# Gate groups of a fused decoder layer reordered around a third staging buffer, and the end of its convolution spread between memory-attention steps

## The diff under test

A third buffer for forget gates; one forget group moves ahead of the memory projections and the two memory gate groups now stand between the last forget groups (`GB` gives the buffer of each). The convolution's first block ends at step 110; its last 14 steps stand two by two behind the first seven memory steps. The layernorm's sums, statistics and reciprocals come three to four steps later; `U` and `US` move to the conv-gate projections, and the eight `ymt` transposes go two by two between those instead of all in one place. `FK` begins two steps later and ends with four instead of two in the last stretch.

```diff
-WGROUPS = [b0, a0, b1, a1, mq0, mk0, mq1, mk1, fg0, mv0, fg1, mv1, fg2, fg3, mg0, mg1, q0, q1, q2, q3, g0, g1]   # shortened
+WGROUPS = [b0, a0, b1, a1, fg0, mq0, mk0, mq1, mk1, mv0, fg1, mv1, mg0, fg2, mg1, fg3, q0, q1, q2, q3, g0, g1]   # shortened
-            gfs = [at(f"gfs_{i}", [128, NJ, GW], BF16, A_V + 4096 * i) for i in range(2)]
+            gfs = [at(f"gfs_{i}", [128, NJ, GW], BF16, (A_V, A_V + 4096, A_WK + 28672)[i]) for i in range(3)]
+            GB = (0, 1, 0, 2)
-            oslots += [("T", 10), ("T", 11), ("CV", 22, 124)]
+            oslots += [("T", 10), ("T", 11), ("CV", 22, 110)]
...
             for r in range(16):
                 put("q", 16 + r // 4, r // 2 % 2, r % 2)
                 oslots.append(("MP", r))
                 if r % 2 == 1 and r < 15:
                     oslots.append(("MS", r // 2 + 1))
-                if r == 4:
-                    oslots.append(("LS",))
-                if r in (5, 7):
+                if r < 7:
+                    oslots.append(("CV", 110 + 2 * r, 112 + 2 * r))
+                if r == 6:
+                    oslots.append(("RS",))
+                if r == 8:
+                    oslots += [("LA",), ("LS",)]
+                if r in (9, 11):
                     for qc in range(2):
-                        put("lm" if r == 5 else "lq", None, 0, qc)
-                if r in (9, 11):
-                    oslots.append(("SR", (r - 9) // 2))
-                if r == 8:
-                    oslots.append(("RS",))
+                        put("lm" if r == 9 else "lq", None, 0, qc)
+                if r in (13, 14):
+                    oslots.append(("SR", r - 13))
                 if r >= 12:
-                    oslots.append(("U", r - 12))
-                if r >= 10:
                     oslots.append(("FK", fk))
                     fk += 1
             for i in range(8):
-                if i == 1:
-                    for j in range(NJ):
+                if 1 <= i < 5:
+                    for j in (2 * i - 2, 2 * i - 1):
                         put("ymt", None, j, 0)
                 put("g", 20 + i // 4, i // 2 % 2, i % 2)
                 oslots.append(("FK", fk))
                 fk += 1
                 if i < 4:
-                    oslots.append(("US", i))
+                    oslots.append(("U", i))
+                if 1 <= i < 5:
+                    oslots.append(("US", i - 1))
             for i in range(8):
                 put("pw", None, i // 2, i % 2)
-                if i in (3, 7):
+                if i % 2 == 1:
                     oslots.append(("FK", fk))
                     fk += 1
...
-                            if gi >= 2 and t == 0:
-                                e.wait_ge(d_gsp[gi % 2], 16)
-                            inst = e.activation(out=gfs[gi % 2][:, t, :], in_=pm_[:, 0:GW], func=AF.Silu)
+                            if gi == 2 and t == 0:
+                                e.wait_ge(d_gsp[0], 16)
+                            inst = e.activation(out=gfs[GB[gi]][:, t, :], in_=pm_[:, 0:GW], func=AF.Silu)
...
                     elif slot[0] == "CV":
...
                         conv(slot[1], slot[2])
-                        if slot[2] == 124:
-                            for ct in range(1, 4):
-                                ... (the three additions into mean)
+                    elif slot[0] == "LA":
+                        e.wait_ge(d_gsp[2], 16)
+                        for ct in range(1, 4):
+                            ... (the same three additions into mean)
```

More of the change, by code:

```diff
@@ L29 @@
 GW = 256
-WGROUPS = [("b", 0), ("a", 0), ("b", 1), ("a", 1), ("mq", 0), ("mk", 0), ("mq", 1), ("mk", 1), ("fg", 0), ("mv", 0), ("fg", 1), ("mv", 1),
-           ("fg", 2), ("fg", 3), ("mg", 0), ("mg", 1), ("q", 0), ("q", 1), ("q", 2), ("q", 3), ("g", 0), ("g", 1)]
+WGROUPS = [("b", 0), ("a", 0), ("b", 1), ("a", 1), ("fg", 0), ("mq", 0), ("mk", 0), ("mq", 1), ("mk", 1), ("mv", 0), ("fg", 1), ("mv", 1),
+           ("mg", 0), ("fg", 2), ("mg", 1), ("fg", 3), ("q", 0), ("q", 1), ("q", 2), ("q", 3), ("g", 0), ("g", 1)]
 MOVING = ("fg", "mg", "mv")
@@ L321, in build_nc @@
             d_wb = [[sem(f"d_wb{i}{h}") for h in range(2)] for i in range(6)]
-            d_gsp = [sem("d_gsp0"), sem("d_gsp1")]
+            d_gsp = [sem("d_gsp0"), sem("d_gsp1"), sem("d_gsp2")]
+            GB = (0, 1, 0, 2)
             d_ycs, d_yms, d_wfst = sem("d_ycs"), sem("d_yms"), sem("d_wfst")
@@ L420, in build_nc @@
                 put_group(wi)
-                behind = {"mq": (0, 1, 2, 3), "fg": (1, 4, 7) if wi == 8 else (2, 5), "mg": (2, 5)}.get(kind, ())
+                behind = {"mq": (0, 1, 2, 3), "fg": (1, 4, 7) if wi == 4 else (2, 5), "mg": (2, 5)}.get(kind, ())
                 tail = oslots[n0:]
@@ L744, in p2_scalar @@
                             e.wait_ge(s_ym, 32)
-                            e.wait_ge(s_lv, 12)
+                        e.wait_ge(s_lv, 6 + 2 * ct)
                         e.activation(out=u2T[:, ct, :], in_=acc[:, ct, :], func=AF.Silu, bias=convp[:, 2, ct:ct + 1],
@@ L780, in p2_scalar @@
                             e.wait_ge(*ev_of[mi])
-                            e.dma_start(out=gscr[:, :, gi * GW:(gi + 1) * GW].rearrange("j p c -> p j c"), in_=gfs[gi % 2][:]).then_inc(d_gsp[gi % 2], 16)
+                            e.dma_start(out=gscr[:, :, gi * GW:(gi + 1) * GW].rearrange("j p c -> p j c"), in_=gfs[GB[gi]][:]).then_inc(d_gsp[GB[gi]], 16)
                         if kind == "ymt" and t == NJ - 1:
@@ L836, in p2_vector @@
                         if r == 0:
-                            for b in range(2):
-                                e.wait_ge(d_gsp[b], 32)
+                            e.wait_ge(d_gsp[0], 32)
+                            e.wait_ge(d_gsp[1], 16)
                         e.wait_ge(s_mpv, r + 1)
@@ L849, in p2_vector @@
                         e.wait_ge(*ev_of[max(m for m, a in enumerate(accs) if a[:2] == ("a", 1))])
-                        if slot[2] == 124:
+                        if slot[2] >= 110:
                             e.wait_ge(*ev_of[nacc("a") - 1])
                         conv(slot[1], slot[2])
-                        if slot[2] == 124:
-                            for ct in range(1, 4):
[L855 to L858, removed]
+                    elif slot[0] == "LA":
+                        e.wait_ge(d_gsp[2], 16)
+                        for ct in range(1, 4):
+                            e.wait_ge(s_cv, 124)
+                            if ct > 1:
+                                e.wait_ge(s_ls, ct - 1)
+                            e.tensor_tensor(out=mean[:], in0=acc[:, 0, :] if ct == 1 else mean[:], in1=acc[:, ct, :], op=ALU.add).then_inc(s_ls, 1)
                     elif slot[0] == "RS":
```

## The computation

```python
h = rmsnorm(x, norm_g); proj = h @ w_in
(cv_a, cv_b, cv_gate, fq, fk, fv, f_logit, fox_gate, mq, mem_gate) = split(proj)
u = cv_a * sigmoid(cv_b)                       # 512 channels
u = causal_depthwise_conv(u, conv_w, conv_b)   # 31 taps
u = silu(layernorm(u, conv_ln_g, conv_ln_b))
y_conv = (u @ w_conv_pw) * silu(cv_gate)
logf = log_sigmoid(f_logit + b_f)
y_fox = fox_attention(fq, fk, fv, logf) * silu(fox_gate)   # 8 heads of 128, causal, 8192 keys
mk, mv = split(rmsnorm(mem, mem_norm_g) @ w_mem_kv)        # 256 memory tokens
y_mem = memory_attention(mq, mk, mv) * silu(mem_gate)      # 4 heads of 128
x = x + concat(y_conv, y_fox, y_mem) @ w_out
out = rmsnorm(x, final_g)
```

## The kernel as it stood

| | kernel before |
|---|---|
| time, median of 3 | 1662.1 us |
| profiled execution: its time | 1662.93 us |
| profiled execution: span of the slowest core | 1661.0 us (cores 1652.7 to 1661.0) |
| TensorE matmuls busy | 1594.6 us (96%) |
| VectorE busy | 755.5 us (45%) |
| ScalarE busy | 937.2 us (56%) |
| first part ends, second part's first matmul | 369.3 us |
| mean granted TensorE clock, cores | 0.991 to 0.993 of 2.4 GHz |

### Profiler output for the unedited kernel

The page is one execution under the profiler, slowest core; times in us unless marked ns, Lnnn a source line. Parts: engine busy times, 40 slices in busy tenths (PEclk is TensorE's granted clock), DMA queues, the critical chain, the costliest instruction groups (busy, mean ns, idle before and its releaser), DMA issues.

```text
span 1661.0 us, 32925 instructions; the slowest of 8 cores (1652.7 to 1661.0 us)
## 1 busy us (share of the span) xinstructions
PE 1594.6 (96%) x10968; PEld 966.2 (58%) x10968; DVE 755.5 (45%) x1815; ACT 937.2 (56%) x1863; POOL 64.9 (4%) x101
## 2 busy tenths in 40 slices
PE   3999798999999999999999999999999999999997
PEld 2456684445656666666565656565565665655443
DVE  4389996612343434344433433443343343343443
ACT  4634233562677777777777768665654654632332
POOL 1011100011000000000000000000000000001000
PEclk9999899999999999999999999999999999999999
DMA  9999943777525152526151506144161451639432
GB/s 260 236 185 215 197 125 65 141 203 163 114 46 110 44 104 57 108 47 115 46 121 33 147 15 152 27 134 95 59 146 39 128 107 53 141 64 199 176 141 88
DMA packets 51855, 192.96 MB, mean 116 GB/s; under 512 B 8048, under 2 KB 12784, under 8 KB 44144
## 3 DMA queue, kind: packets, MB, share of 16 engines
q0 software_dynamic: 13792, 65.54, 24.9%
q1 hardware_dynamic: 33456, 121.12, 24.0%
q10 hardware_dynamic: 4448, 4.19, 0.8%
HBM read 243.79 MB, written 12.58 MB: 154 GB/s over the span
## 4 chain that ended last, share of the span: by engine, by line
PE 77%; DVE 11%; DMA 6%; issue 3%; ACT 2%; DVEq 0%; POOL 0%; SPq 0%; ACTq 0%; POOLq 0%
PE pm L1064 25%; PE pm L1050 23%; DVE acc L806 9%; PE pO L1098 8%; PE pS L1085 7%; PE pm L1116 6%; PE pmm L677 6%; DMA xp<-x_all 3%; DMA xb<-x_own 2%; DMA wv<-w_out 2%; ACT P L1176 1%; DVE hb L818 1%; ACT xp L262 1%; PE pmm L680 0%; PE pmm L664 0%
## 5 line engine op out<-in xcount | busy, mean ns | idle before, releaser
L1050 PE MATMUL pm<-wv,xT 128*128 128x384 bf16 (+1 forms) x3072 | 515.5, 309 | 0.0
L1064 PE MATMUL pm<-xT,wk 128*128 128x512 bf16 x2048 | 505.9, 379 | 0.0
L1173 ACT ACTIVATE P<-pS,bdg,rstd 128x128 bf16<-128x128 f32 x512 | 233.3, 456 | 288.5 <-PE pS L1085 204.7
L1050 PEld LDWEIGHTS pm<-wv,xT 128*128 128x128 bf16 x3072 | 285.6, 98 | 116.9
L1064 PEld LDWEIGHTS pm<-xT,wk 128*128 128x128 bf16 x2048 | 184.6, 98 | 148.4
L1176 ACT ACTIVATE P<-pS,bnd,rstd 128x384 bf16<-128x384 f32 (+2 forms) x448 | 264.5, 590 | 0.0
L1098 PEld LDWEIGHTS pO<-V,P 128*128 128x128 bf16 x2304 | 189.1, 98 | 122.4 <-issue 8.1
L1098 PE MATMUL pO<-V,P 128*128 128x129 bf16 x2304 | 256.7, 221 | 1.4 <-DVE P L1271 1.0
L1085 PE MATMUL pS<-qT,KT 128*128 128x384 bf16 (+3 forms) x768 | 250.2, 326 | 5.9 <-ACT P L1176 5.1
L1179 ACT ACTIVATE P<-pS,bnd,rstd 128x384 bf16<-128x384 f32 (+2 forms) x256 | 170.1, 672 | 91.1 <-PE pS L1085 81.2
L1210 DVE CAST KT<-pm 128x512 bf16<-128x512 f32 x128 | 88.5, 691 | 234.0 <-PE pm L1064 233.9
(11 more groups left out here) (136 smaller groups left out, 868.0 us busy)
## 6 DMA issues: line engine op xcount, KB each, us to landing
xp<-x_all SPq DMA_DIRECT2D x128, 512.0 KB, 5.2
xT<-x_t POOLq DMA_DIRECT2D x32, 1024.0 KB, 12.5
wb<-w_pack POOLq DMA_DIRECT2D x44, 512.0 KB, 14.0
xp<-w_in SPq DMA_DIRECT2D x32, 512.0 KB, 7.8
xb<-x_own SPq DMA_DIRECT2D x8, 1024.0 KB, 13.4
xo<-x_own SPq DMA_DIRECT2D x8, 1024.0 KB, 6.5
out<-obuf SPq DMA_DIRECT2D x16, 512.0 KB, 2.7
wv<-w_out POOLq DMA_DIRECT2D x8, 512.0 KB, 21.2
```

The costliest lines, as they stand in the source:

```text
L1050: inst = e.matmul(out=pm[gi % 2][:, 0:w], lhsT=x_[:, k, i * 128:(i + 1) * 128], rhs=wv[:, k, c0:c0 + w], start=(k == 0), stop=(k == 15))
L1064: inst = e.matmul(out=pm[gi % 2][:], lhsT=wk[:, k, h * 128:(h + 1) * 128], rhs=x_[:, k, :], start=(k == 0), stop=(k == 15))
L1173: inst = e.activation(out=P[t % NPB][:, 0:128], in_=pS[t % 2][:, 0:128], func=AF.Exp, bias=bdg[c % 2][:, kt, h:h + 1], scale=r_)
```

## Expected

TensorE was taken as the bound where the change acts: 10.6 + 2.7 + 4.2 + 3.6 + 2 = 23.1 us gross, less 1.5, net 21.6, so 1640.5 us, range 1637 to 1647.

## Measured

New time over old: 0.9902, so faster.

The changed kernel takes 1647.0 us (median of eight runs; the kernel before, run beside it eight times, 1662.6 us). The ratio to the kernel before is 0.9902, 95% interval 0.9890 to 0.9913: 16.3 us less, where 21.6 were forecast.

The account below looks back on a forecast made before the run.

Parts of the forecast that it names:

- TensorE is the bound; what the first part gains should reach the end.: In the first part TensorE works gaplessly except four waits; the second part is unchanged, so gains should reach the end.
- 10.6 us gone, and 2.7 us of clock.: ScalarE's eviction wait for the first forget group's store, 10.6 us, goes, with 2.7 us of lowered clock behind it.
- The 4.2 us wait and the 3.6 us of the transposes go.: Memory step 2's 4.2 us wait behind VectorE's convolution goes as steps move; the transposes' 3.6 us hides once spread.
- The 2 us of half clock behind them: Half clock behind the memory step 2 and transpose waits may add 2 us to the gain, an estimate.
- Given back ... I take off 1.5 us.: New costs: VectorE's memory steps just fit; sums before `lm` and reciprocals before transposes are tight; 1.5 us off the gain.
- The way to slower, K weights arriving one at a time.: Later-started K weight pieces, 7.8 us each, landing singly would delay the first K projection 47 us: 1687 us, held unlikely.

## Afterwards

### Why the prediction came out right in direction and 5 us too large

**The main cause.** The gain of 16.3 us (ratio 0.9902, interval 0.9890 to 0.9913) comes from two changes, of which one alone is worth nothing and the other alone half. The convolution on VectorE set when the memory attention could begin; the 10.6 us that TensorE spent waiting for the first forget group's store to DRAM lay in its shadow. With the new group order and the third buffer alone the kernel took as long as before (ratio 0.9996) and TensorE waited 13.8 us for VectorE's first memory results instead (core 1; 13.2 in the mean). With the convolution's end, norm and transposes moved alone it gained about 8 us (0.9952). Both together gain 16.3, so about 7.6 us exist only jointly. With the last 14 convolution steps put back in front, and all else changed, 9.8 of the 16.3 us were lost (0.9961).

**"TensorE is the bound; what the first part gains should reach the end."** The first half was said too simply. The chain of work that ended last shows it, core 0 before the change, by line between 60 and 420 us (L806 is a convolution step):

```profile
by line: DVE acc L806 41.1%; PE pmm L677 25.9%; PE pm L1050 7.8%; issue 6.4%; PE pm L1064 6.2%; PE pmm L680 1.9%; PE pmm L664 1.9%; PE pT L620 1.0%; DVE acc L802 0.8%; DVE uext L887 0.7%; PE pSm L606 0.7%; DVE mean L858 0.7%; DVEq L805 0.7%
```

The 148 us of convolution in it (41.1% of 360) lie between 89 and 267 us, in a stretch of the chain on VectorE with no projection in between; after the change the convolution has 5.5% of it (core 1). The list of TensorE's waits does not show that, as it books each wait only under what ended it. The sum still held, because it also took the convolution out of the way. The second half held: from the first matmul of the second part to the end it is 1286.2 us before and 1285.9 after, mean of the cores, although a new wait came into it.

**"10.6 us gone, and 2.7 us of clock."** Held inside the whole change: no eviction waits for a store, and where the clock was granted at 0.50 and 0.81 it is at 1.00. The reason given, the first group moved ahead "and the others in buffers of their own", was half wrong. The third group still shares the first one's buffer; it does not wait because the first store now lands in 13 to 17 us and has 71 to 75 us before its buffer is written again (before the change it took 37 to 39 us, and the buffer was wanted first). And with two buffers in the new order the ratio is the same (0.9901).

**"The 4.2 us wait and the 3.6 us of the transposes go."** Held; 0.6 us is left for the transposes. The 2 us of half clock behind them were an estimate without rows: on core 0 before the change they were 2.8 us (granted clock 0.71 from 272 to 276 us and 0.60 from 336 to 340: 4.00 x 0.29 + 4.00 x 0.40), and they are gone.

**The step that failed: "Given back ... I take off 1.5 us."** It looked only at the stretch behind the convolution. There it was right: 0.9 us for the sums before `lm` and 0.6 for the reciprocals before the transposes. The forecast left out the place to which the first forget group was moved. There its accumulations of 1.75 us meet evictions of conv a that leave VectorE only every 3.2 us: 3.3 us of waits on every core. Putting the first memory q group (3.45 us an accumulation) in front takes that wait away and the kernel gains about 3.3 us more (0.9882). A wait behind a late V weight piece grew from 0.2 to 1.0 us in the mean, up to 2.2; two short groups stand next to each other there, but that this is the cause is not shown, as the wait fell to 0.2 with the memory q group in front and the two still neighbours. Together the first part has 5.6 us of waits more in the mean (3.3, 0.8, 0.9 and 0.6), for 1.5 forecast. Behind it TensorE, ahead by 15 to 20 us, now comes to the log forget gates of the first key chunk (`lc`) before ScalarE has made them: 1.6 to 2.0 us on six of eight cores, and 1.5 to 1.7 us of lower clock behind it on three of these.

The waits taken away were sized well, those brought in were not. On core 0, whose rows the prediction used, 18.4 us of waits and 5.5 of lower clock (2.7 and 2.8) are gone, 23.9 against 23.1 forecast; 4.8 us of waits came; the second part's first matmul moved by 19.3 us (369.3 to 350.0). In the mean of the cores it moved by 18.2, so 3.4 of the 5.3 us that are missing were lost there.

**The way to slower, K weights arriving one at a time.** It did not come true: no matmul waits for a K piece. On core 1 the last is scaled at 355.6 us and the first K projection begins at 381.1. A weak form of it did: on core 1 ScalarE waited 2.8 us for one of the last pieces, with its squares for the first key chunk behind it, and with the pieces placed earlier the `lc` wait fell from 1.3 to 0.7 us in the mean and the time by 1.7 us, which is inside the uncertainty.

**Left open.** In both kernels some cores take 4 to 9 us longer over the second part than others (1282 to 1292 us). In every run that is counted, of every kernel here, it is one core of each pair 0 and 1, 2 and 3, 4 and 5, 6 and 7 whose span is longer, by 5 to 9 us, and which of the two it is changes from run to run. What picks it was not tried. The measured time is that of the slowest core, so it need not move by the 18.5 us of the mean span; the 1.9 us between the first part's 18.2 and the measured 16.3 are traced to no wait.

The Trainium skill (Perfetto Trace Analysis, "Optimization Strategies") advises to optimize the engines that block the critical path when TensorE is idle waiting for others. The trace agrees, once the path is read and not the longest wait: the wait that ScalarE held for the store was 10.6 us long and worth nothing alone.

### What to carry to other kernels

Before a wait is booked as a gain, find what the waiting engine would have met next: here the convolution ended at 266 to 268 us whatever TensorE had waited for before it. Where a group of work is moved, compare its time per accumulation with the pace at which the PSUM tiles in front of it are emptied, 1.75 against 3.2 us here. A store that has to land before its buffer is written again wants distance first; a third buffer is worth trying where the order leaves none.

### What the runs showed of the hardware

The four gate stores of the changed kernel, 512 KB each and the same instruction, took 13 to 17, 39 to 43, 9 to 16 and 3 us to land, by core, in the order in which they are issued. The second is issued near 190 us, where the DMA engines are fully busy (share 0.99 to 1.07 from 188 to 212 us, core 0); the last near 247, where the share is 0.34 to 0.54. That the load makes the difference is likely and was not tried by itself.

The clock can go down with short waits too. On core 7 a wait of 2.2 us, ending at 176.4 us, is followed by a window at 0.67, and after the 1.8 us for `lc` core 1 shows 0.57:

```profile
178.00:182.00 4.00, 4.00 (x27) 3.05 (x26) 3.69 (x4) 0.59 (x2) 0.00 (x0) 0.67 1.04 223
```

On core 1 the three waits of 1.0 to 1.3 us between 120 and 128 us left it at 1.00. The length of the wait does not decide it alone: of the six cores that wait for `lc`, three (1.8 to 2.0 us) show a lower clock behind it and three (1.6 and 1.7 us) 1.00, and a wait of 1.8 us for `mkT` on core 4 left 1.00 as well. The granted 0.50 before the change is the 1.2 GHz level; a value between the two levels is the mean of a window of 4 us. The Trainium skill (TensorE: Matmul & The Clock Gate, "What's actually happening") states the same two levels, 1.2 GHz for an idle array and 2.4 GHz for a busy one. By that rule, too, a wait can cost more than its own length, and the trace agrees: 1.7 us of clock behind the 1.8 us for `lc` on core 1.
